# Wide scores with the tokens as weights, own queries first in the stream, and near queries in three rounded passes

### What does this kernel compute?

```python
h = rmsnorm(x, mix_norm_g[l])
proj = h @ w_in[l]
dq, dk, dv, sq, sk, sv, gcols = jnp.split(proj, SPLIT_POINTS, axis=-1)
...
# dilated_group: query t attends t, t-dil, ..., t-window
s = jnp.einsum('bnqrhe,bnkrhe->bnrhqk', qb, kk).astype(jnp.float32) * scale
s = s - slopes[:, None, None] * (dil * step).astype(jnp.float32)
s = jnp.where(valid[:, None, None], s, NEG)
m = jnp.max(s, axis=-1, keepdims=True)
p = jnp.exp(s - m)
den = jnp.sum(p, axis=-1, keepdims=True)
o = jnp.einsum('bnrhqk,bnkrhe->bnqrhe', (p / den).astype(v.dtype), vv)
...
# dilated_mixer: the groups are mixed by their softmax denominators
...
mk, mv = jnp.split(mn @ w_ckv[l], 2, axis=-1)   # keys and values of the 256 memory tokens
```

### What was edited?

The scores, the probabilities applied to the tokens, the order of the stream and the projection of the near queries are changed:

- The stream and TensorE begin with the four far queries; the memory's key tiles are spread between the other early tiles. The own tokens are loaded first, then two weight tiles, then the memory. The token blocks are loaded one behind each of eight tiles from the ninth on (before: one behind each of eight tiles from the seventh on), and the tables behind tile 22.
- The norm of the own tokens is no longer applied to them before the wide queries are projected; it is applied when a query is taken out of its bank.
- Scores of both wide groups are taken together: the tokens of one remainder by 8 are the weights, the absorbed queries of both groups (196 or 200 columns) the moving side. The scores so come with tokens on partitions; VectorE multiplies them by each token's norm, TensorE transposes them, and the maximum is taken on the transposed bank.
- The probabilities of both groups are turned through the projection banks, scaled by VectorE, and applied to the tokens together, 192 to 200 columns a product.
- The near queries are projected in three rounded passes of 130 columns from split weight tiles and split own tokens instead of one fp32 product each. Four more tiles are split by ScalarE and GpSimd.
- Buffers are laid out anew for this.

The core of the diff:

```diff
-MID = (S - (POS_OWN - GROUPS[1][0])) // STEP_MID
-MID_FIRST = S // STEP_MID - MID
-MID_HALO = MID + 1
-WIDE_KEYS = STEP_MID * MID
-MID_COLS = OWN + 2 * DIL_H
+MID_STEP = P - (GROUPS[1][0] + OWN) // NB
+MID_STEPS = P - MID_STEP
+FAR_X, MID_X = OWN // NB, OWN // 4
+FAR_0, MIDS, FAR_1 = DIL_H * FAR_X, DIL_H * (MID_X + 1), DIL_H * (FAR_X + 1)
+QP_R = FAR_0 + MIDS + FAR_1
...
-    order = [("mk", n) for n in range(4)]
-    order += [("q", 2, 0), ("q", 2, 1), ("mk", 4), ("q", 2, 2), ("q", 2, 3), ("mk", 5), ("kt", 2, 0), ("kt", 2, 1), ("mk", 6),
-              ("kt", 2, 2), ("kt", 2, 3), ("mk", 7), ("q", 1, 0), ("q", 1, 1), ("mv", 0), ("mv", 1), ("q", 1, 2), ("q", 1, 3),
-              ("kt", 1, 0), ("kt", 1, 1), ("mv", 2), ("mv", 3), ("kt", 1, 2), ("kt", 1, 3)]
-    order += [("mv", i) for i in range(4, 8)]
+    order = [("q", 2, h) for h in range(DIL_H)] + [("mk", 0), ("mk", 1), ("kt", 2, 0), ("kt", 2, 1), ("mk", 2), ("kt", 2, 2), ("kt", 2, 3),
+             ("mk", 3), ("q", 1, 0), ("q", 1, 1), ("mk", 4), ("q", 1, 2), ("q", 1, 3), ("mk", 5), ("kt", 1, 0), ("kt", 1, 1), ("mk", 6),
+             ("kt", 1, 2), ("kt", 1, 3), ("mk", 7)] + [("mv", i) for i in range(8)]
...
-    return n < W_TAIL and STREAM[n][0] in ("mk", "mv", "nk", "nv", "k", "v")
+    return n < W_TAIL and (STREAM[n][0] in ("mk", "mv", "nk", "nv", "k", "v") or STREAM[n][:2] == ("q", 0) and len(STREAM[n]) == 3)
...
-EARLY = ([("mk", n) for n in range(4)]
-         + [("q", 2, 0), ("q", 2, 1), ("mk", 4), ("q", 2, 2), ("q", 2, 3), ("mk", 5), ("kt", 2, 0), ("qp", 2, 0), ("mk", 6),
-            ("kt", 2, 1), ("qp", 2, 1), ("mk", 7), ("q", 1, 0), ("q", 1, 1), ("x_sums",), ("mv", 0), ("q", 1, 2), ("q", 1, 3),
-            ("kt", 1, 0), ("qp", 1, 0), ("mv", 1), ("kt", 1, 1), ("qp", 1, 1)])
+EARLY = ([("q", 2, h) for h in range(DIL_H)] + [("mk", 0), ("mk", 1), ("kt", 2, 0), ("mk", 2), ("qp", 2, 0), ("kt", 2, 1), ("mk", 3),
+         ("qp", 2, 1), ("q", 1, 0), ("q", 1, 1), ("mk", 4), ("q", 1, 2), ("q", 1, 3), ("mk", 5), ("kt", 1, 0), ("mk", 6), ("qp", 1, 0),
+         ("kt", 1, 1), ("mk", 7), ("qp", 1, 1), ("x_sums",), ("mv", 0), ("mv", 1)])
 LATE_VALUES = [("mv", 2), ("mv", 3)]
 
-X_UNDER = {("q", 2, 0): 0, ("q", 2, 1): 1, ("mk", 4): 2, ("q", 2, 2): 3, ("mk", 5): 4, ("qp", 2, 0): 5, ("mk", 6): 6, ("qp", 2, 1): 7}
+X_UNDER = {("q", 1, 0): 0, ("q", 1, 1): 1, ("mk", 4): 2, ("q", 1, 2): 3, ("q", 1, 3): 4, ("mk", 5): 5, ("mk", 6): 6, ("mk", 7): 7}
+X_AFTER = {8: 0, 10: 1, 12: 2, 14: 3, 16: 4, 18: 5, 20: 6, 21: 7}
 X_SPREAD = ("mv", 0)
 
-ROUND_UNDER = {("mk", 1): (4,), ("mk", 3): (5,), ("mk", 4): (6,), ("mk", 5): (7,), ("mk", 6): (8,), ("mk", 7): (9,),
-               ("mv", 0): (10, 11), ("mv", 1): (12, 13), ("qp", 1, 1): (14, 15)}
-ACT_ROUNDS = 24
+ROUND_UNDER = {("mk", 0): (2,), ("mk", 2): (3,), ("q", 1, 0): (4,), ("mk", 4): (5,), ("q", 1, 3): (6,), ("mk", 6): (7,), ("mk", 7): (8, 9),
+               ("x_sums",): (10, 11), ("mv", 0): (12, 13), ("mv", 1): (14, 15)}
+ACT_ROUNDS = 28
...
-            load_mem(0)
+            sp.dma_start(h_own[:, :, :], x[:, :, POS_Q:S].rearrange("k p t -> p k t")).then_inc(first_own_in, 16)
             sp.dma_start(col[:, :], columns).then_inc(const_in, 16)
             load(0)
+            sp.dma_start(idn[:, :], ident).then_inc(idn_in, 16)
+            load(1)
+            load_mem(0)
             load_mem(1)
-            load(1)
-            sp.dma_start(h_own[:, :, :], x[:, :, POS_Q:S].rearrange("k p t -> p k t")).then_inc(first_own_in, 16)
-            sp.dma_start(idn[:, :], ident).then_inc(idn_in, 16)
+            for n in range(2, RAW):
+                load(n)
+            sp.dma_start(lam_rows.rearrange("p i e -> p (i e)"), lambdas).then_inc(lam_in, 16)
             sp.wait_ge(slope_ok, 3 * DIL_H)
             sp.dma_start(slopes_dram.rearrange("p c -> (p c)").unsqueeze(0), slope_row[0:1, :]).then_inc(slope_out, 16)
-            load(2)
-            load(3)
-            load(4)
-            load(5)
-            sp.dma_start(lam_rows.rearrange("p i e -> p (i e)"), lambdas).then_inc(lam_in, 16)
-            for k in range(NK):
-                load_x(k)
-                load(6 + k)
-            sp.wait_ge(slope_out, 16)
-            sp.dma_start(small[:, 108:111], slopes_dram).then_inc(slope_in, 16)
-            mid_cols, far_cols = (slice(DIL_AT[g], DIL_AT[g] + DIL_N[g]) for g in (1, 2))
-            for h in range(DIL_H):
-                sp.dma_start(mid_rows[32 * h:32 * h + 32, :], bias_dil[0:P:STEP_MID, mid_cols]).then_inc(wide_table_in, 16)
-            for i in range(STEP_N):
-                sp.dma_start(far_rows_in[8 * i:8 * i + 8, :], bias_dil[0:P:STEP_N, far_cols]).then_inc(wide_table_in, 16)
-            for t in range(HALO):
-                for first, cols in ((0, mid_cols), (64, far_cols)):
-                    rows = slice(first + 32 * t, first + 32 * t + DIL_H)
-                    sp.dma_start(edge_rows[rows, 0:cols.stop - cols.start],
-                                 bias_dil_halo[t:t + 1, cols].to_broadcast([DIL_H, cols.stop - cols.start])).then_inc(wide_table_in, 16)
-            for n in range(6 + NK, W_TAIL):
+            for n in range(RAW, W_TAIL):
                 load(n)
+                if n in X_AFTER:
+                    load_x(X_AFTER[n])
+                if n == 22:
+                    load_tables()
...
+            root(own_rt, first_own_ms, 1, first_own_root)
+            root(mem_rt, mem_ms, 1, mem_root)
...
-                        last = pe.matmul(ps[:, qp_bank(g, pair, k), j * Q:(j + 1) * Q], raw_tile(TILE["kt", g, 2 * pair + j])[:, k, :],
-                                         q_wide[:, g - 1, 2 * pair + j, :], start=True, stop=True)
+                        last = pe.matmul(ps[:, qp_bank(g, pair, k), j * Q_WIDE:(j + 1) * Q_WIDE],
+                                         raw_tile(TILE["kt", g, 2 * pair + j])[:, k, :], q_wide[:, g - 1, 2 * pair + j, :],
+                                         start=True, stop=True)
...
+            own_first_sums()
             for item in EARLY:
                 if item[0] == "mk":
                     if item[1] == 0:
                         pe.wait_ge(mem_lo, NK)
                     project(item, item, MEM, lambda k: mn_hi[:, k, :], lambda k: mn_lo[:, k, :])
                 elif item[0] == "q":
-                    pe.wait_ge(own_normed, 1)
+                    pe.wait_ge(own_gained, 1)
                     project_own(item, TILE[item])
...
-            for a in range(4):
+            for c in range(NB):
+                s, r = divmod(c, 4)
+                first, n = (0, FAR_0 + MIDS) if s == 0 else (FAR_0, MIDS + FAR_1)
                 for k in range(NK):
-                    for r in range(4):
-                        c = 4 * a + r
-                        last = pe.matmul(ps[32 * r:32 * r + 32, SC, a * SLOTS:(a + 1) * SLOTS], qp_far[:, k, 32 * c:32 * c + 32],
-                                         far_tokens(x_raw[:, k, :], c), start=(k == 0), stop=(k == NK - 1),
-                                         tile_position=(0, 32 * r))
-            last.then_inc(wide_s, 1)
-            for k in range(NK):
-                for j in range(4):
-                    row = x_raw[:, k, :]
-                    tokens = mid_tokens(row, 2 + j, MID_FIRST - 1) if j < 2 else far_tokens(row, 12 + j)
-                    last = pe.matmul(ps[32 * j:32 * j + 32, SC + 1, 0:MID_HALO if j < 2 else SLOTS], q_edge[:, k, 32 * j:32 * j + 32],
-                                     tokens, start=(k == 0), stop=(k == NK - 1), tile_position=(0, 32 * j))
-            last.then_inc(wide_s, 1)
-            for r in range(4):
-                for k in range(NK):
-                    last = pe.matmul(ps[:, SC + 2 + r // 2, (r % 2) * MID:(r % 2 + 1) * MID], qp_mid[:, k, r * P:(r + 1) * P],
-                                     mid_tokens(x_raw[:, k, :], r), start=(k == 0), stop=(k == NK - 1))
-            last.then_inc(wide_s, 1)
+                    last = pe.matmul(tile_bank(c)[:, 0:n], x_raw[:, k, c::NB], qp_all[:, k, r, first:first + n],
+                                     start=(k == 0), stop=(k == NK - 1))
+                if c % 2:
+                    last.then_inc(wide_s, 1)
...
+            def score_turns(i):
+
+                key = ("rows", i)
+                pe.wait_ge(s_turned, 4)
+                wait_bank(key)
+                if i == 1:
+                    pe.wait_ge(s_edge_ok, 3)
+                    for s in range(2):
+                        last = pe.transpose(ps[0:4 * DIL_H, FILL[key] % 2, s * P:(s + 1) * P],
+                                            s_edge[:, s].rearrange("p t g h -> p (t g h)"), idn[:, :])
+                else:
+                    for b in range(4):
+                        source = s_far[:, b * P:(b + 1) * P] if i == 0 else s_mid[:, (i - 2) * 2 + b // 2, b % 2, :]
+                        last = pe.transpose(ps[:, FILL[key] % 2, b * P:(b + 1) * P], source, idn[:, :])
+                last.then_inc(pj_ready, 1)
+
```

(174 more changed lines are left out.)

466 lines of the change are left out of this document (227 added, 239 removed).

### What did one profiled run look like?

The page is one execution under the profiler, slowest core; times in us unless marked ns, Lnnn a source line. Parts: engine busy times, 40 slices in busy tenths (PEclk is TensorE's granted clock), DMA queues, the critical chain, the costliest instruction groups (busy, mean ns, idle before and its releaser), DMA issues.

```text
span 774.4 us, 12671 instructions; the slowest of 8 cores (766.4 to 774.4 us)
## 1 busy us (share of the span) xinstructions
PE 704.9 (91%) x5367; PEld 646.5 (83%) x5367; DVE 361.5 (47%) x639; ACT 223.0 (29%) x453; POOL 182.1 (24%) x112
## 2 busy tenths in 40 slices
PE   3866698899959998999999999999999999999996
PEld 2865688689959987888888878888999979999995
DVE  4344534421261224656747657455222231567775
ACT  5122324115351632221222212212210212443343
POOL 5411244000002581007005104200010000644442
PEclk9967799999989998999999999999999999999999
DMA  8982173401017643012010210210689999889960
GB/s 249 308 267 72 64 246 130 146 0 55 2 55 232 197 157 109 8 48 109 1 55 22 88 55 1 109 28 1 199 269 322 325 328 303 285 274 318 320 241 28
DMA packets 34922, 116.65 MB, mean 151 GB/s; under 512 B 3873, under 2 KB 7586, under 8 KB 34354
## 3 DMA queue, kind: packets, MB, share of 16 engines
q1 hardware_dynamic: 34002, 112.42, 44.7%
q10 hardware_dynamic: 864, 3.41, 1.3%
HBM read 113.20 MB, written 2.62 MB: 150 GB/s over the span
## 4 chain that ended last, share of the span: by engine, by line
PE 78%; DVE 10%; DMA 3%; issue 3%; ACT 3%; SPq 2%; POOL 1%; DVEq 0%; POOLq 0%; ACTq 0%
PE ps L1196 16%; PE ps L790 7%; PE ps L860 6%; PE ps L862 5%; PE ps L861 5%; PE ps L772 5%; PE ps L774 5%; PE ps L773 5%; PE ps L804 3%; PE ps L895 2%; PE ps L948 2%; DMA raw<-w_stream 2%; PE ps L991 2%; PE ps L979 2%; PE ps L1007 2%
## 5 line engine op out<-in xcount | busy, mean ns | idle before, releaser
L706 POOL TENSOR_TENSOR w_lo<-raw,w_hi 128x1024 fp32r<-128x1024 f32 x40 | 97.5, 2443 | 199.0 <-ACT w_hi L1840 197.5
L1196 PEld LDWEIGHTS ps<-xg,tail_raw 128*128 128x128 f32 x832 | 96.3, 190 | 1.5
L1196 PE MATMUL ps<-xg,tail_raw 128*128 128x130 f32 x832 | 97.1, 275 | 0.0
L860 PE MATMUL ps<-w_hi,h_hi 128*128 128x256 f32 x256 | 75.0, 293 | 0.7
L790 PE MATMUL ps<-h_own,raw 128*128 128x130 f32 x576 | 70.6, 281 | 4.9 <-DVE attn L1383 4.7
L790 PEld LDWEIGHTS ps<-h_own,raw 128*128 128x128 f32 x576 | 69.3, 197 | 6.0 <-issue 5.3
L861 PE MATMUL ps<-w_lo,h_hi 128*128 128x256 f32 x256 | 73.3, 286 | 0.0
L862 PE MATMUL ps<-w_hi,h_lo 128*128 128x256 f32 x256 | 73.2, 286 | 0.0
L772 PE MATMUL ps<-h_hi,w_hi 128*128 128x512 f32 (+1 forms) x192 | 72.1, 376 | 0.4 <-DVE attn L1312 0.3
L774 PE MATMUL ps<-h_hi,w_lo 128*128 128x512 f32 (+1 forms) x192 | 68.1, 355 | 0.0
L773 PE MATMUL ps<-h_lo,w_hi 128*128 128x512 f32 (+1 forms) x192 | 68.0, 354 | 0.0
(11 more groups left out here) (287 smaller groups left out, 1343.6 us busy)
## 6 DMA issues: line engine op xcount, KB each, us to landing
tail_raw<-w_stream SPq DMA_DIRECT2D x102, 512.0 KB, 7.3
raw<-w_stream SPq DMA_DIRECT2D x92, 512.0 KB, 6.4
x_raw<-x SPq DMA_DIRECT2D x8, 512.0 KB, 14.7
attn<-mem SPq DMA_DIRECT2D x2, 512.0 KB, 6.3
mem_keys<-attn ACTq DMA_DIRECT2D x1, 1024.0 KB, 8.8
mem_values<-attn ACTq DMA_DIRECT2D x1, 1024.0 KB, 5.4
mk<-mem_keys SPq DMA_DIRECT2D x1, 1024.0 KB, 22.6
mv<-mem_values SPq DMA_DIRECT2D x1, 1024.0 KB, 14.6
```

The source lines that it names most:

```text
L706: pool.tensor_tensor(lo, raw_tile(n), hi.bitcast(F32), ALU.subtract).then_inc(w_ready, 1)
L860: pe.matmul(out_ap, hi[:, k, tokens], w_hi[:, place, k, :], start=(k == 0), stop=False)
L1196: last = pe.matmul(ps[:, pair_bank(key), j * Q:(j + 1) * Q], raw_tile(n)[:, k, :], source[:, k, :], start=(k == 0), stop=(k == NK - 1))
```

### What were the times without the change?

| | |
|---|---|
| median of 3 runs | 777.33 us (777.25 to 791.33) |
| the profiled execution, its own time | 776.15 us |
| span of its slowest core (766.4 to 774.4 us over the cores) | 774.4 us |
| TensorE products busy | 704.9 us (91%) |
| TensorE weight loads busy | 646.5 us (83%) |
| VectorE busy | 361.5 us (47%) |
| ScalarE busy | 223.0 us (29%) |
| GpSimd busy | 182.1 us (24%) |
| moved by DMA | 116.65 MB, 151 GB/s |

### What was predicted before the run?

TensorE was taken to bound the kernel, with hardly a gap from about 250 us; 15 + 12 + 8 saved and 5 + 3 + 1.5 + 7 added gave 18.5 us saved, so 758 us, range 745 to 771.

### Did it help?

The edit cost 1.4% of the run time.

The kernel with the change took 789.32 us in the median of 4 runs (782.56 to 824.46), the kernel before 777.29 us beside it (4 runs, 776.67 to 791.33). The ratio is 1.0136, with a 95% interval of 1.0088 to 1.0184: slower by 1.4%, some 10 us. The profiled execution took 785.76 us, and the span of its slowest core was 783.8 us (772.8 to 783.8 over the cores; before 766.4 to 774.4).

A forecast was written before the change was run, and what follows sets the result against it.

The forecast's parts named there:

- 7 added: Near queries: halved rounded passes, 24 of 130 columns at 3.8 us against 2.0, four times, with the rounding waited for: 7 us added.
- 12 saved: Wide scores: 64 products with tokens as weights at 325 to 360 ns, 22 us instead of about 35: 12 us saved.
- 15 saved: Start: own queries first and stored tokens no longer ahead of weights cut TensorE's idle time: 15 us saved, some of it clock.
- first rounded tile: Start: the first rounded tile starts later than before, at about 20 us by estimate.
- applied probabilities: Wide values: 64 products of about 195 columns take 21 us where 128 took 31.5: 8 us saved.
- turning of the scores: Before the softmax: scores are scaled, transposed and evacuated on VectorE's latency: 5 us added.
- that of the probabilities: Wide values: the probabilities' four turns now wait for VectorE: 3 us added.
- value projections: One more VectorE operation ahead of the token split delays the value projections: 1.5 us added.
- what is lost or won early does arrive at the end: TensorE has hardly a gap from about 250 us on, so what is saved before should arrive at the end.
- strongest way to the other side: Early stretch, held by GpSimd splits, saves nothing; transposes and near queries cost twice the estimate: 790 us; slower given 0.06.

### Why was the prediction wrong?

The main cause of the measured outcome: the near queries in three rounded passes cost 16.1 us more than the same four projections in full fp32 products did (23.3 us with the wait for their rounding against 7.2), and ate the 8 us that the rest of the change had saved by then. Some 10 of the 16.1 us are TensorE's clock, which fell to half behind that wait. With the near queries alone put back to full products the kernel took 0.9866 of the time before (0.9841 to 0.9890) instead of 1.0136; with the rounded near queries as the only change to the kernel before it took 1.0251 (1.0186 to 1.0316). Both move the passes together with the rounding of the own tokens and the split of four weight tiles.

**The step that failed most: near queries, "7 added".** I took 3.8 us for the 24 passes of a query, from half of a row of 315 ns, against 2.0 us for eight full products, and four times the difference. That alone is 7.2 us: the wait for the rounding was named but had no term of its own, and the clock behind it had none either. The wait came, 2.4 us. And the clock fell: to 0.50 (1.2 GHz) on all eight cores, on three of them by the time the passes began and on the other five 1 to 3 us into them, and it stayed there through all the near queries. On the profiled core these took 20.5 us, 96 passes of 213 ns, with TensorE busy throughout. With the wait filled by twelve products of the identity, whose result nothing uses, no core fell to 0.50 and the near queries took 10.4 us where the clock was full; on the same chip, with the wait unfilled, all eight fell. With passes of 256 columns in the same place five of eight cores fell, and the clock rose again within 4 us. So the long stay at half clock needed both, the wait and the narrow passes. The Trainium skill (TensorE: Matmul & The Clock Gate, "Why this matters for your kernels") warns that idle gaps between bursts of matmuls bring the half clock back, but names longer gaps than this one; here 2.4 us were enough, and the measurement decides. Its section "What's actually happening" has sustained activity release the full clock again; here 20 us of narrow passes without an idle gap stayed at half, so the measurement decides there too.

The size of a pass was also misread. The 315 ns were the mean length of 92 records of two widths, and neighbouring records overlap. Apart, and then two starts of the kernel before in a row:

```profile
L774 PE MATMUL ps<-h_hi,w_lo 128*128 128x258 f32 x64 | 18.0, 282 | 0.0
L774 PE MATMUL ps<-h_hi,w_lo 128*128 128x512 f32 x28 | 11.0, 392 | 0.0
```

```profile
258.43 0.28 PE L773 MATMUL ps<-h_lo,w_hi 128*128 128x258 f32 x1
258.55 0.28 PE L774 MATMUL ps<-h_hi,w_lo 128*128 128x258 f32 x1
```

A pass of 258 columns starts 120 ns after the one ahead of it. At full clock one of 130 columns took 108 ns and one of 256 took 118, so below 258 columns the price of a pass hardly goes by them, and 24 of 130 take 2.6 us, even less than I said.

Of the 16.1 us, 2.4 are the wait, 3.2 are 96 passes at 108 ns where 32 products of 224 ns stood (10.4 against 7.2), and the rest, some 10, is the clock. Another 1.5 us went missing behind them, where the first near keys still ran at low clock (0.50 until 260 us, 0.93 over the next 4).

**Wide scores, "12 saved": 4.3.** The scores of both wide groups are now 64 products with tokens as weights. They took 481 ns each, not 325 to 360. I had scaled from products whose weights lie side by side; here they are every eighth token, and their loads took 336 ns instead of 190. With weights side by side the same products took 21.2 us instead of 30.4, which is the 22 us I had forecast. The kernel before read the tokens at a stride on the moving side and the change reads them at a stride on the weights' side. The products of this stage took 31 us before and take 30.7 now; all that was saved is a wait of 3.9 us. That the old price was the stride too wasn't tried: no run took it from the moving side. The Trainium skill (SBUF — State Buffer, "Door 1: The DMA port swizzle") says that each access that crosses to another 16-byte line pays a penalty; a stride of 32 bytes crosses at every weight, and the trace agrees by 336 against 190 ns. The Trainium skill (TensorE: Matmul & The Clock Gate, "LDWEIGHTS (loading the stationary operand)") sets the time of a load by its columns; here two loads of 128 columns differ, and the measurement decides.

**The start, "15 saved": 4.9.** Up to the first wide score, the core of the change and, below it, that of the kernel before (us, busy us by engine, clock, DMA share, GB/s):

```profile
0.00:128.30 128.30, 99.50 (x717) 95.61 (x718) 48.54 (x93) 40.84 (x63) 41.54 (x40) 0.89 0.66 202
```

```profile
0.00:133.20 133.20, 92.58 (x644) 88.14 (x645) 57.83 (x98) 44.63 (x76) 46.81 (x45) 0.86 0.62 191
```

Own queries did come first: TensorE worked from 8.8 us on, without a gap until 27.6, and its idle time in this stretch fell by 11.8 us, from 40.6 to 28.8. But its busy time rose by 6.9. The sums of squares for the norms, each a product with one column, went from VectorE to TensorE: for the own and the memory tokens VectorE had added up the eight blocks first, and for the stored tokens 16 products stand where 8 were, since the sums are wanted in two orders. The chain of waits of the change has them, and below it that of the kernel before (start us, us, what):

```profile
8.88 3.75 PE ps L813 x32
...
22.98 4.63 PE ps L813 x32
27.61 3.41 issue
...
107.88 5.49 PE ps L851 x32
```

```profile
15.13 3.82 DVE o_all L1347
18.94 2.03 DVE o_all L1349
...
98.55 1.92 PE ps L812 x16
```

Those three take 13.9 us of TensorE, where the same sums took 2.9 us before by the groups of lines (16 instructions, 1.9 us; 8 instructions, 1.0 us). The diff shows it in the list comprehensions of the sums, and I had put it at nothing. Not all 11 us are lost, since VectorE's two reductions of 3.8 and 2.0 us are gone from the chain. But the sums also cost clock. In those of the memory's tokens it fell to half although TensorE had had no idle gap since 8.9 us (columns as above):

```profile
24.00:25.00 1.00, 1.00 (x11) 1.00 (x11) 0.00 (x0) 0.61 (x1) 0.00 (x0) 1.00 1.11 348
25.00:26.00 1.00, 1.00 (x7) 1.00 (x7) 0.00 (x0) 0.00 (x0) 0.00 (x0) 0.52 0.95 256
```

The memory's first key tile, behind the wait that followed, ran at half clock for its first 4.4 us (passes 0.21 us apart, then 0.12).

The first rounded tile also came at 31.0 us and not at 20, and behind it two waits of 4.2 and 4.7 us remain. How the 10 us that I had too much divide among these isn't shown; no run put the sums back.

**What held.** The applied probabilities saved 7.5 us (8 forecast), the turning of the scores cost 4.6 (5), that of the probabilities 1.8 (3), the value projections 2.0 (1.5). And from 258 us on the difference hardly changed: what is lost or won early does arrive at the end. The forecast's strongest way to the other side, 790 us, came close to the time, in part by luck. It had near queries at twice the estimate, and they came at 2.3 times; but it had no word of the clock, had the start save nothing where it saved 4.9, and doubled the transposes, which held their estimate.

### What carries over to other kernels?

Price a wait on TensorE not by its length alone, but also by the clock at which the next stage will run after it: 2.4 us of waiting, with narrow passes behind it, cost some 13 here. A rounded pass with a weight load of its own has a price that narrow operands hardly lower (108 ns for 130 columns, 118 for 256), so at 130 columns three of them cost more (324 ns) than the full product (224 ns) even at full clock, before any rounding and splitting. Take that price from the distance of two starts: the mean length in a row counts overlap twice, and may mix widths. And a stride in an operand isn't gone when the operands change sides; look at the row of the weight loads, not only at that of the products.

### What did the runs show of the hardware that was not expected?

- TensorE without an idle gap stayed at a granted clock of 0.50 for 15 to 20 us in rounded passes of 130 columns: 17.5 to 19.9 us from the first to the last high-by-high pass of the near queries on the eight cores of the change (means of 0.50 to 0.58), and on seven of eight where this part stood alone. The eighth met the same wait and took 10.5 us at 1.00.
- The clock also fell from 1.00 to 0.50 with no wait ahead of it: on the slowest core of the change TensorE had been busy without a gap from 8.9 us on, and at 25 us, some 2 us into 32 instructions of one column, the clock was at half. On five of the eight cores it fell within these instructions, on the other three in the wait behind them. So a low clock doesn't need an idle gap. Passes of 256 columns ran 4.4 us at half before it came back.
- Rounded passes with a fresh 128 x 128 weight load took 108 ns with 130 columns, 118 ns with 256 and 120 ns with 258 at full clock, by the distance of their starts; those of 512 columns took 230 ns by the chain of waits.
- A 128 x 128 weight load in fp32 took 190 ns from neighbouring elements and 336 ns from every eighth, and the product behind it 334 and 481 ns.
